# Every second slab of weights, from the 25th on, issued by GpSimd in place of SyncE

## What was changed

Slabs 25, 27, ..., 85 (counted from 0) are issued by GpSimd, in order, behind all its other work, with the same wait on the reader of slab `at - 12`. They raise semaphores of their own, one for each odd place of the ring. SyncE issues the rest.

```diff
+SHARED = 2 * RING
...
+        odd_slab_in = [sem(f"odd_slab_in{s}") for s in range(RING)]
...
         def arrived(name, i):
             at = place[name, i]
+            if at >= SHARED and at % 2:
+                return odd_slab_in[at % RING], 16 * ((at - SHARED) // RING + 1)
             return slab_in[at % RING], 16 * (at // RING + 1)
...
             for at, (name, i, width, _) in enumerate(ORDER):
+                if at >= SHARED and at % 2:
+                    continue
                 if at >= RING:
                     sp.wait_ge(*read_by[at - RING])
...
             pool.dma_start(hank[0:CHUNK, :, :], bass.AP(scratch.tensor, 0, [[1, CHUNK], [REL, A_HEADS], [1, WIN]])).then_inc(hankel_in, 16)
+            for at, (name, i, width, _) in enumerate(ORDER):
+                if at >= SHARED and at % 2:
+
+                    pool.wait_ge(*read_by[at - RING])
+                    pool.dma_start(ring[:, at % RING, 0:width], weights[name][i]).then_inc(odd_slab_in[at % RING], 16)
```

## The program it belongs to

```python
mod = silu(c) @ w_ada + b_ada                      # shift1, scale1, gate1, shift2, scale2, gate2
u = rms_norm(h, g_mix) * (1 + scale1) + shift1
qa, ka, va, q_lat, kv_lat, gpre_a, gpre_b = split(u @ w_in)
y_a = sliding_window_gqa(qa, ka, va, ...) @ w_br_a
y_b = latent_attention(q_lat, kv_lat, ...) @ w_br_b
h = h + gate1 * ((sigmoid(gpre_a) * y_a + sigmoid(gpre_b) * y_b) @ w_out)
u = rms_norm(h, g_ffn) * (1 + scale2) + shift2
h = h + gate2 * ((silu(u @ w_ffn_gate) * (u @ w_ffn_up)) @ w_ffn_down)
```

## Baseline

| what | value |
|---|---|
| time, median of 3 runs | 265.73 us (265.0 to 268.68) |
| profiled execution, span of its slowest core | 264.6 us |
| spans of the 8 cores | 261.3 to 264.6 us |
| TensorE busy | 217.6 us (82%) |
| VectorE busy | 88.8 us (34%) |
| ScalarE busy | 50.9 us (19%) |
| GpSimd busy | 20.4 us (8%) |
| DMA moved | 85.93 MB, mean 325 GB/s |
| queue q1, SyncE's issues | 13540 packets, 85.27 MB, 95.9% of the engines' time |
| queue q0, GpSimd's issues | 112 packets, 0.27 MB, 0.5% |

### Profiler output for the unedited kernel

One profiled execution on the slowest core, in us unless ns is written; L12 is line 12 of the kernel. 1 busy time (PEld: TensorE's weight loads), 2 busy tenths in 40 slices (PEclk: granted clock), 3 DMA queues, 4 the chain that ended last, 5 costly groups with the idle time before them and its releaser, 6 DMA issues.

```text
span 264.6 us, 2246 instructions; the slowest of 8 cores (261.3 to 264.6 us)
## 1 busy us (share of the span) xinstructions
PE 217.6 (82%) x867; PEld 80.5 (30%) x867; DVE 88.8 (34%) x176; ACT 50.9 (19%) x96; POOL 20.4 (8%) x21
## 2 busy tenths in 40 slices
PE   1998796999999899999647694898877988877785
PEld 0332232344244334566311221232111222211134
DVE  0247999532314848992341203110100020100004
ACT  2344312334543123230200004100000100100000
POOL 2002995000000000000000000000000000000000
PEclk9999599999999999998858887688888888888888
DMA  6999999999999999999999999999999999999991
GB/s 154 269 343 353 325 350 346 305 351 347 339 337 313 331 350 343 334 359 333 333 359 341 342 338 346 311 315 346 342 346 344 341 350 344 338 346 339 324 301 61
DMA packets 14013, 85.93 MB, mean 325 GB/s; under 512 B 1670, under 2 KB 2350, under 8 KB 5681
## 3 DMA queue, kind: packets, MB, share of 16 engines
q1 hardware_dynamic: 13540, 85.27, 95.9%
q0 software_dynamic: 112, 0.27, 0.5%
q10 hardware_dynamic: 350, 0.25, 0.3%
HBM read 85.50 MB, written 0.27 MB: 324 GB/s over the span
## 4 chain that ended last, share of the span: by engine, by line
DMA 52%; PE 29%; DVE 12%; ACT 3%; SPq 2%; issue 1%; DVEq 0%; ACTq 0%
DMA ring<-w_ffn_gate 24%; PE bank L722 15%; DMA ring<-w_down 12%; DMA ring<-w_br 9%; DVE junk L524 8%; DMA ring<-w_ada 7%; PE bank L802 2%; PE bank L803 2%; PE bank L857 1%; PE bank L913 1%; PE bank L914 1%; PE bank L949 1%; PE bank L779 1%; PE bank L938 1%; SPq L304 1%
## 5 line engine op out<-in xcount | busy, mean ns | idle before, releaser
L722 PE MATMUL bank<-ring,u 128*64 128x512 f32 (+2 forms) x288 | 73.9, 639 | 10.6 <-DMA ring<-w_ffn_up 5.1
L524 DVE CUSTOM_DVE_ANT_0 junk<-ring,csilu,lane 128x1024 f32<-128x1024 f32 x32 | 47.0, 1469 | 16.2 <-DMA ring<-w_ada 15.6
L722 PEld LDWEIGHTS bank<-ring,u 128*64 128x64 f32 x288 | 26.1, 152 | 54.8 <-issue 23.4
L722 PE MATMUL bank<-ring,fT 128*64 128x512 f32 (+1 forms) x136 | 25.5, 521 | 7.2 <-DMA ring<-w_down 5.9
L699 DVE TENSOR_TENSOR sg<-sg,bank 128x512 f32<-128x512 f32 (+1 forms) x3 | 1.9, 642 | 52.1 <-ACT sg L501 52.1
L327 POOL TENSOR_TENSOR u<-u,rs 128x512 f32<-128x512 f32 x8 | 17.1, 2172 | 0.1
L503 ACT ACTIVATE fT<-bank 128x512 f32<-128x512 f32 (+1 forms) x3 | 1.7, 563 | 75.3 <-PE bank L1007 75.3
L722 PEld LDWEIGHTS bank<-ring,fT 128*64 128x64 f32 x136 | 9.2, 154 | 22.8 <-DMA ring<-w_down 11.5
L722 PE MATMUL bank<-ring,csb 128*64 128x512 f32 x64 | 15.5, 605 | 0.0
L759 PE MATMUL bank<-ring,u 128*128 128x256 f32 x16 | 6.4, 483 | 5.2 <-issue 2.6
L722 PE MATMUL bank<-ring,oAT 128*64 128x512 f32 x16 | 5.6, 859 | 6.1 <-DMA ring<-w_br 6.1
(11 more groups left out here) (180 smaller groups left out, 185.9 us busy)
## 6 DMA issues: line engine op xcount, KB each, us to landing
ring<-w_ada SPq DMA_DIRECT2D x16, 1024.0 KB, 18.2
ring<-w_down SPq DMA_DIRECT2D x9, 1024.0 KB, 29.4
ring<-w_gate SPq DMA_DIRECT2D x8, 1024.0 KB, 20.7
ring<-w_ffn_gate SPq DMA_DIRECT2D x8, 1024.0 KB, 33.1
ring<-w_ffn_up SPq DMA_DIRECT2D x8, 1024.0 KB, 32.0
ring<-w_ga SPq DMA_DIRECT2D x4, 1024.0 KB, 12.1
ring<-w_gb SPq DMA_DIRECT2D x4, 1024.0 KB, 12.6
ring<-w_br SPq DMA_DIRECT2D x4, 1024.0 KB, 21.6
```

Source lines behind the costliest of these rows:

```text
L524: product = nc.vector.tensor_tensor_reduce(out=junk[:], in0=w[:, n * D:(n + 1) * D], in1=csilu[:], scale=1.0, scalar=bcol[:, b_at + at + k ...
L722: last = mm(dst[half * T:(half + 1) * T, 0:n], left, w[:, half * n:(half + 1) * n], start=start, stop=stop)
```

## Measured

Run time went up by 0.82%.

The changed kernel takes 268.68 us (median of 20 runs, 266.77 to 278.99), the kernel before 265.93 us (median of 20 runs beside it). The ratio is 1.0082, with a 95% interval from 1.0057 to 1.0106: a loss of 0.8%, or 0.0082 x 265.93 = 2.2 us. The comparison leaves disturbed executions out, so the two medians differ by a little more than the ratio says. The profiled execution took 266.97 us, close to the fastest, so its trace shows only a part of the loss: 263.6 us as the mean of the eight cores' spans, against 262.7 us before.

What follows compares the result with a forecast made beforehand. The prediction took the DMA transfers to bound the kernel where the change acts. Perhaps 0 to 2 us added at the end, against about 1 us from filled gaps, was summed as 265.7 + 1 us; it predicted 266.5 us, 262 to 275.

Steps and rivals of the forecast that it cites:

- Transfers bound the kernel, and 338 GB/s hold: Long stretch, 160 to 229 us: transfers bound it, 338 GB/s should hold, and slabs from the 25th on take as long.
- The two queues share evenly, and slabs of a pair land together: Shared slabs: if queues share engines evenly, a pair lands together, up to 3.1 us later for the first, none for the second.
- TensorE catches up, so that only the end matters: Slab pairs: TensorE catches up, with 4.66 us of work against 6.3 us per pair.
- The end adds 0 to 2 us: End of the kernel: perhaps 0 to 2 us added, as two small slabs of the last pieces sit in one queue.
- A second queue may fill gaps, 1 us: Transfers: a second queue may fill gaps of the first, worth about 1 us against the loss.
- Uneven queues, TensorE left behind at the end, 275 us: Last 19 us: one queue runs ahead, leaving TensorE six pairs, 9 us, behind: 275 us; chance of slower 0.26.

## Review

### Why the prediction was right, and where its terms were off

The prediction was 266.5 us, within 2%, a loss of about 1 us; the loss measured is 2.2 us (1.0082, 1.0057 to 1.0106). Its sum, 265.7 + 1 us, is 266.7 us, and it does not take off the 1 us that was named against the loss; with it taken off, the terms come to no change at all, so that the forecast of a small loss is in part luck.

The main cause: two queues that share the DMA engines move the same bytes at the same rate, but side by side, so that each slab is complete later, when a part of what is read behind it has already been moved. At the end TensorE cannot make that up: it starts slab 79, with a fixed chain of work behind it, at 252.2 us in place of 249.8 us, while the last weights land at 259.0 us in both. With the last 14 slabs back in a single queue, and 24 slabs still issued by GpSimd, the kernel took 1.0008 of the time before (0.9987 to 1.0029). Slab 79 was then read 9.2 us ahead of the last landing, as before (9.3 us), and not 6.8 us as in the change. With all 62 slabs from slab 24 on in GpSimd's queue the kernel took 0.9994 (0.9976 to 1.0012). So no cost of GpSimd as the issuer or of its queue shows; what costs is the mixing of two queues at the end. The change was not timed beside these two kernels, so this rests on the ratios to the kernel before and on the traces.

Step by step:

- "Transfers bound the kernel, and 338 GB/s hold": right. It is 339 GB/s in the same stretch after the change, and the last weights land no later (259.0 us in both, as the mean of the cores).
- "The two queues share evenly, and slabs of a pair land together": the first is right, 171.5 and 170.5 GB/s from 140 to 160 us. The second holds on some cores only. On the slowest core TensorE's waits turned from 0.67 to 1.10 us for each slab into 2.08 and 2.44 us ahead of two slabs; on two of the eight it still waited for each slab by itself (0.54 to 1.62 us), and slab 79 was late there too, by 2.7 and 1.5 us. The Trainium skill, in DMA: Bandwidth & Descriptors, section "Issuing engines are not separate DMA queues", says that transfers of different issuing engines run on the same 16 DMA engines and interleave, and that several issuers save only issue time. The traces here agree: 343 GB/s with one queue, 171.5 + 170.5 with two.
- "TensorE catches up, so that only the end matters": right for this change. TensorE reads the first `out` slab 2.3 us later as well (151.9 against 149.5 us as the mean of the cores), and that cost nothing: with the end alone taken out of the sharing it was as late there (152.2 us), and all of the loss was gone.
- "The end adds 0 to 2 us": the term that was too small, and for a reason that was wrong. It was put down to two small last slabs in one queue. With these pieces back in one queue, in order, the loss stayed (1.0132, 1.0106 to 1.0158). What moved is slab 79, ahead of the pieces: TensorE starts it 2.4 us later (252.2 against 249.8 us), since slab 80 and some of the pieces have taken their share of the transfers before it. From its start TensorE still has both slabs, the transposes and the pieces to do, 11.1 to 11.4 us on six of the eight cores, with hardly a wait. Before the change this work took 13.0 us on average, of which an estimated 0.7 us were waits for the last transfers; only about this much of the delay could be hidden. 2.4 less 0.7 us leaves an estimated 1.7 us, near the 2.2 us measured.
- "A second queue may fill gaps, 1 us": did not happen. The rate is the same to 1 GB/s.
- "Uneven queues, TensorE left behind at the end, 275 us", the way to slower: it did not happen in this change, since sharing starts at slab 25, ahead of the attention. Slab 24 did land 12 to 16 us behind slab 25, but TensorE computes there without waiting for slabs (42.44 of 44.00 us busy from 66 to 110 us), and the slabs of the down product landed in order. Something like it did happen when sharing began at slab 49, though not by uneven service: SyncE's queue moved more bytes, but GpSimd's was short. Its slabs landed in 11.9 us, those of the full one in 42.9 us, TensorE read the last `out` slab 13.6 us late on the slowest core, and the kernel took 1.020 (1.0171 to 1.0228) of the time before.

Open: how the 2.2 us are divided between the late slab 79, the late slab 80 and cores on which TensorE's clock falls at the end (in the profiled execution one core, with a granted clock of 0.84 from 251 to 262 us, took 12.5 us from slab 79 on). The traces of this one execution of each kernel differ by only 0.9 us in the mean span, since the granted clock was higher after the change; that is worth about 1.1 us from slab 79 on (an estimate, from 12.65 us for the chain at 0.81 and 11.15 us at 1.00), and no run shows that the change brought it. Moving the transposes out of the chain gave 1.0069 (1.0042 to 1.0095), too close to the change to say, and at a lower clock than the change had (0.72 to 0.81 on six cores from 251 to 262 us).

### What to carry to other kernels

If a kernel streams through a ring and the consumer reads in a fixed order, bytes per second are only half of the matter; the other half is when each slab is complete, and for that one queue did better here than two. Here, with the DMA share at 1.00, a second issuing engine gained nothing. If two queues must be mixed, these runs suggest three things: mix them where the reader has slack, start the second before the first holds a backlog, and let the last slabs, behind which a fixed chain of work follows, come from one (here the last 14; with only the last six in one queue the loss stayed, 1.0132).

To see such a loss in a profile, take the time from the start of a late slab's matmuls to the last landing; rate and DMA share do not show it. And compare chains of TensorE work only between cores with the same granted clock.

### What the runs showed of the hardware

TensorE's granted clock differed from core to core and from execution to execution, and the mixing of queues does not explain it. From 160 to 229 us it was 0.78 to 0.82 on six cores and 0.93 and 0.95 on two before, and 0.86 to 0.95 on all eight after the change. For the same matmuls TensorE was busy for 54.60 us at 0.78 and 46.08 us at 0.95. But two kernels that issue the slabs up to 71 just as the change does were lower again. With the last 14 slabs in one queue it was 0.78 to 0.81 on six cores and 0.90 and 0.91 on two, with the transposes moved ahead 0.77 to 0.81 on six and 0.92 and 0.93 on two (the two rows are of the slowest core of each, in this order):

```profile
160.00:229.00 69.00, 53.72 (x206) 17.29 (x204) 5.72 (x11) 5.44 (x12) 3.76 (x7) 0.78 1.00 338
160.00:229.00 69.00, 53.70 (x204) 16.81 (x206) 5.71 (x11) 5.44 (x12) 6.47 (x12) 0.78 1.00 339
```

So the higher clock in the trace of the change is not shown to come from the change.

The clock also falls for a few microseconds behind some long waits. In the down product of the change five of the eight cores have a group of 16 matmuls that takes 5.35 us, where 3.65 us is its time at a granted clock of 1.00, each behind a wait of 2.03 to 2.90 us (on the slowest core at 238.55 us, with a granted clock of 0.81 from 237 to 246 us). With the last six slabs alone in one queue, one core ran the eight matmuls of slab 79, after a wait of 2.86 us, in 3.68 us in place of 1.94 us. Not every such wait is followed by a fall: the same core ran 16 matmuls in 3.65 us after a wait of 2.67 us.

A transfer of 1 MB from GpSimd's queue was as good as one from SyncE's: with every slab from 24 on in it, the rate was 338 GB/s and the time to landing 29.4 us for `down`, both as with SyncE. GpSimd spends about 0.54 us for an issue (13.41 us for 25 of them).
